# Hybrid attention / state-space block on eight cores: late bias loads by block, another order in the last attention pairs, and a last stage with merged gates, root and normed rows in smaller or earlier steps

## What was changed

- The biases of the late modulation rows are loaded one block of 512 at a time, behind the second weight item of each block, instead of all eight blocks behind the fourth item.
- In the pairs that project nothing ahead (the last ones), VectorE rounds the next pair's keys of the first head at step 1 and the maxima are placed at step 3; before, this was step 3 and step 4.
- VectorE splits 3 pieces beyond the one just used, and no longer a whole ring, before it multiplies and merges the gated branches; the second transposition of the merged rows is placed one piece sooner. The residual sums come after fewer splits.
- The row sum of squares goes through `Ln` and `Exp` on ScalarE, with the first half's sum as the bias from GpSimd; before, GpSimd added the halves and took the root.
- The normed rows are scaled, transposed and split in four quarters of 256 columns (banks 0, 1, 4, 5), no longer in two halves.
- TensorE makes three products with the identity into a free bank behind the output projection. Their result isn't used.

```diff
@@ -1290,19 +1290,19 @@
...
 
+def projects(p):
+
+    return p + AHEAD < PAIRS
+
...
 
-    ahead = [("proj", p + AHEAD, j) for j in range(NT // 2)] if p + AHEAD < PAIRS else [None] * (NT // 2)
+    ahead = [("proj", p + AHEAD, j) for j in range(NT // 2)] if projects(p) else [None] * (NT // 2)
     turns = [("turn", p + 1, j) for j in range(3)] if p + 1 < PAIRS else [None] * 3
...
-
-def max_step(p):
-
-    return 3 if p + AHEAD < PAIRS else 4
 
@@ -1366,7 +1366,8 @@
...
 
-        wkv_in, par_in, rows_in = sem("wkv_in"), sem("par_in"), sem("rows_in")
+        wkv_in, par_in = sem("wkv_in"), sem("par_in")
+        rows_in = [sem(f"rows_in{j}") for j in range(2)]
         wq_in = [sem(f"wq_in{j}") for j in range(QW // 512)]
@@ -1431,10 +1432,10 @@
...
                 sp.dma_start(late[:, i % LATE_RING].rearrange("p k n -> p (k n)"), io["w_late"][i]).then_inc(late_in[i % LATE_RING], 16)
-                if i == LATE_ITEMS - 1:
-                    sp.dma_start(modrows[:].rearrange("p b n -> p (b n)"), io["b_mod_late"].partition_broadcast(P)).then_inc(rows_in, 16)
-                if i % LATE_ITEMS == 0 and i // LATE_ITEMS < RAW_KEPT:
-                    n = i // LATE_ITEMS
+                n, j = divmod(i, LATE_ITEMS)
+                if j == 1:
+                    sp.dma_start(modrows[:, n], io["b_mod_late"][n * 512:(n + 1) * 512].partition_broadcast(P)).then_inc(rows_in[n % 2], 16)
+                if j == 0 and n < RAW_KEPT:
                     sp.dma_start(tail_raw[:, n], io["w_tail"][n]).then_inc(tail_in[n], 16)
@@ -1573,7 +1574,7 @@
...
                         jobs[name](*which)
-                    if p + 1 < PAIRS and x in (max_step(p), 5):
+                    if p + 1 < PAIRS and x in (3, 5):
                         maxima(p + 1, x // 5)
@@ -1802,8 +1803,7 @@
...
                 o = taken(dve, "late", n)
-                if n == 0:
-                    dve.wait_ge(rows_in, 16)
+                dve.wait_ge(rows_in[n % 2], 16 * (n // 2 + 1))
                 dve.tensor_tensor(modrows[:, n], o, modrows[:, n], ALU.add).then_inc(ev_v, 1)
@@ -1851,12 +1851,14 @@
...
                     empty(slots[0])
-                    if nxt and x == 3:
+                    if nxt and x == 3 and projects(p):
                         keys_rounded(p + 1, 0)
...
                         normed(p - 1)
+                    if nxt and x == 1 and not projects(p):
+                        keys_rounded(p + 1, 0)
                     if x < LATE_ITEMS:
@@ -1866,7 +1868,7 @@
...
                             queries_rounded(p + 1)
-                        if x == max_step(p):
+                        if x == 3:
                             maximum(p + 1, 0)
@@ -1965,7 +1967,8 @@
...
 RAW_KEPT = 6
-NORM_AHEAD = 3
+GATE_AHEAD = 3
+IDLE_PRODUCTS = 3
 WHOLE = 8
@@ -1985,6 +1988,9 @@
...
 TAIL = {x: n for n, x in enumerate(tail_order())}
+QUARTER = 256
+NORM_BANKS = (0, 1, 4, 5)
+SLICE_TURNS = HALVES + len(NORM_BANKS)
 TAIL_BANKS = {"ga": (2, 3), "gb": (4, 0), "wa": (1, 5), "wb": (6, 7), "wo": (2, 3)}
@@ -2011,14 +2017,15 @@
...
         hs = sb("hs", [P, 2, FS])
-        ss = sb("ss_e", [P, 3])
+        ss = sb("ss_e", [P, 5])
         ps = k.banks(st, "ps_e")
...
         sig_ok, prod_a, mg_ok, turned, thi, tlo = (sem(n) for n in ("sig_ok", "prod_a", "mg_ok", "turned", "thi", "tlo"))
-        x1_ok, sqr_ok, rs_ok, xn_ok = sem("x1_ok"), sem("sqr_ok"), sem("rs_ok"), sem("xn_ok")
+        x1_ok, sqr_ok, bias_ok, rs_ok, xn_ok = sem("x1_ok"), sem("sqr_ok"), sem("bias_ok"), sem("rs_ok"), sem("xn_ok")
+        chain_a = sem("chain_a")
         relu_ok, hs_ok, out_ok, stored = sem("relu_ok"), sem("hs_ok"), sem("out_ok"), sem("stored")
-        chain_v, chain_p = sem("chain_v"), sem("chain_p")
+        chain_v = sem("chain_v")
         shift2, scale2, gate1, gate2 = (modrows[:, 2 * j:2 * j + 2].rearrange("p b n -> p (b n)") for j in range(4))
@@ -2131,32 +2138,33 @@
...
                     matrix_piece("wb", 8, uu, half, i)
-            rows_of = [[half * 512 + j * P for j in range(4)] for half in range(HALVES)]
             for rows in range(2):
...
                     for i in (2 * rows, 2 * rows + 1):
-                        if (half, i) == (1, 1):
+                        if (half, i) == (1, 0):
                             pe.wait_ge(mg_ok, 2)
-                            turn(1, mg, 1, rows_of[1])
+                            turn(1, mg, 1, [512 + j * P for j in range(4)])
                         matrix_piece("wo", 4, mT, half, i)
-            for half in range(HALVES):
-                pe.wait_ge(xn_ok, half + 1)
-                turn(2 + half, mg, half, rows_of[half])
+            for _ in range(IDLE_PRODUCTS):
+                pe.matmul(ps[:, 7], ident, const[:, 0:512], start=True, stop=True)
+            for q, norm_bank in enumerate(NORM_BANKS):
+                pe.wait_ge(xn_ok, q + 1)
+                turn(HALVES + q, mg, norm_bank, [q * QUARTER, q * QUARTER + P])
 
...
                 for i in range(4):
-                    if s == 0 and i % 2 == 0:
-                        pe.wait_ge(tlo, 3 + i // 2)
+                    if s == 0:
+                        pe.wait_ge(tlo, HALVES + i + 1)
                     products([ps[:, 6 + s % 2]], h2, "w1", s, i, 2, i == 0, i == 3, 2 * i)
...
                 if s >= 2:
-                    pe.wait_ge(tlo, 4 + s - 1)
-                turn(4 + s, hs[:, s % 2], 2 + s % 2, [j * P for j in range(FS // P)])
+                    pe.wait_ge(tlo, SLICE_TURNS + s - 1)
+                turn(SLICE_TURNS + s, hs[:, s % 2], 2 + s % 2, [j * P for j in range(FS // P)])
 
@@ -2166,12 +2174,13 @@
...
                     turn_slice(s + 1)
-                pe.wait_ge(tlo, 4 + s + 1)
+                pe.wait_ge(tlo, SLICE_TURNS + s + 1)
                 for i in range(4):
...
         def _(act):
+            step = Chain(act, chain_a)
             next_hi = WHOLE
@@ -2191,7 +2200,7 @@
...
                 act.wait_ge(turned, n + 1)
-                act.activation(dst, ps[:, bank].rearrange("p (j n) -> p j n", n=P), ACT.Copy).then_inc(thi, 1)
+                act.activation(dst, ps[:, bank, 0:dst.shape[1] * P].rearrange("p (j n) -> p j n", n=P), ACT.Copy).then_inc(thi, 1)
 
@@ -2222,24 +2231,30 @@
...
                         act.activation(uu[0][:], uT[:], ACT.Copy).then_inc(st_hi, 1)
+            act.preload_act_table_set(LN_EXP)
             hi_before("wb", 1, 3)
+            turned_hi(0, mT[0][:, 0:4], 0)
+            hi_to(TAIL["wo", 0, 2] + 2)
+            turned_hi(1, mT[0][:, 4:8], 1)
             for half in range(HALVES):
-                turned_hi(half, mT[0][:, 4 * half:4 * half + 4], half)
-                hi_before("wo", 1, 0)
-            for half in range(HALVES):
-                hi_before("wo", 0, 3) if half == 0 else hi_to(TAIL["wo", 1, 3] + NORM_AHEAD)
+                hi_to(TAIL["w1", 0, half] + 1)
                 act.wait_ge(x1_ok, half + 1)
...
                 ins.then_inc(sqr_ok, 1)
-            for half in range(HALVES):
-                turned_hi(2 + half, h2[0][:, 4 * half:4 * half + 4], half)
+            act.wait_ge(sqr_ok, 2)
+            act.wait_ge(bias_ok, 1)
+            step(act.activation(ss[:, 3:4], ss[:, 1:2], ACT.Ln, bias=ss[:, 2:3], scale=1.0 / D))
+            act.activation(ss[:, 4:5], ss[:, 3:4], ACT.Exp, scale=-0.5).then_inc(rs_ok, 1)
+            hi_to(TAIL["w1", 0, 2] + 1)
+            for q, norm_bank in enumerate(NORM_BANKS):
+                turned_hi(HALVES + q, h2[0][:, 2 * q:2 * q + 2], norm_bank)
 
...
                 if s >= 2:
-                    act.wait_ge(turned, 4 + s - 1)
+                    act.wait_ge(turned, SLICE_TURNS + s - 1)
                 act.wait_ge(relu_ok, s + 1)
...
@@ -2303,18 +2318,15 @@
...
             for half in range(HALVES):
-                lo_before("wb", half, 7)
+                lo_to(TAIL["wb", half, 7] + 1 + GATE_AHEAD)
                 done(dve, "wb", half, 7)
...
                 dve.tensor_tensor(mg[:, cols], mg[:, cols], sig[:, 2 + half], ALU.add).then_inc(mg_ok, 1)
-                if half == 0:
-                    lo_before("wb", 1, 3)
-                else:
-                    lo_before("wo", 1, 0)
+                lo_to(TAIL["wb", 1, 3] + 1 + GATE_AHEAD if half == 0 else TAIL["wo", 0, 2] + 1)
                 turned_lo(half, mT[1][:, 4 * half:4 * half + 4], mT[0][:, 4 * half:4 * half + 4], half)
             for half in range(HALVES):
-                lo_before("wo", 0, 3) if half == 0 else lo_to(TAIL["wo", 1, 3] + NORM_AHEAD)
+                lo_to(TAIL["wo", 1, 3] + 1 if half == 0 else TAIL["w1", 0, 0] + 1)
                 done(dve, "wo", half, 3)
@@ -2323,16 +2335,28 @@
...
+
+            def normed(q):
+                cols = slice(q * QUARTER, (q + 1) * QUARTER)
+                dve.scalar_tensor_tensor(mg[:, cols], mg[:, cols], ss[:, 4:5], shift2[:, cols], ALU.mult, ALU.add).then_inc(xn_ok, 1)
+
+            def normed_lo(q):
```

(28 more changed lines are left out.)

## The computation

```python
mod_x = jnp.split(c_act @ w_mod[l] + b_mod[l], N_MOD, axis=-1)      # six blocks of 1024
...
def merge_branches(att, y_ssm, z, ga, gb, ssm_norm_g, w_proj_a, w_proj_b, w_out):
    ...
    merged = jax.nn.sigmoid(ga) * (att @ w_proj_a) + jax.nn.sigmoid(gb) * (u @ w_proj_b)
    return merged @ w_out

x = x + mod_x[2] * merge_branches(att_x, y_x, z_x, ga_x, gb_x, *merge_w)
hx2 = modulate(rmsnorm(x, norm2_g[l]), mod_x[3], mod_x[4])
x = x + mod_x[5] * (jnp.square(jax.nn.relu(hx2 @ w_mlp1[l])) @ w_mlp2[l])
```

## Baseline

| | before |
|---|---|
| median of 3 runs, us | 953.14 (952.62 to 953.29) |
| the profiled execution: time / span of its slowest core, us | 950.29 / 948.1 |
| spans of cores 0 to 7, us | 936.1, 945.7, 945.6, 939.9, 940.6, 947.9, 935.9, 948.1 |
| core 7: TensorE busy / VectorE busy / ScalarE busy / GpSimd busy | 93% / 69% / 49% / 46% |
| core 7, 783 to 842 us: TensorE busy, DMA share, GB/s | 52.41 of 59, 1.00, 326 |
| core 7, 842 to 850 us: TensorE busy, granted clock | 2.86 of 8, 0.65 |
| core 7, 850 to 870 us: TensorE busy, granted clock | 20.00 of 20, 0.88 |
| core 7, 870 to 930 us: TensorE busy, DMA share, GB/s | 60.00 of 60, 1.00, 340 |

### Profiler output for the unedited kernel

How to read it: one execution, slowest core, us unless ns; L and a number is a source line. 1 busy time by engine, 2 the same in 40 slices (tenths; PEclk the granted TensorE clock), 3 DMA queues, 4 the chain that set the end, 5 groups by cost and what they waited for, 6 DMA issues and landing times.

```text
span 948.1 us, 12897 instructions; the slowest of 8 cores (935.9 to 948.1 us)
## 1 busy us (share of the span) xinstructions
PE 881.0 (93%) x4895; PEld 717.5 (76%) x4895; DVE 650.3 (69%) x682; ACT 465.2 (49%) x785; POOL 439.0 (46%) x468
## 2 busy tenths in 40 slices
PE   5869979999999999999999999889998899959997
PEld 0348868789798797987978877678887767748886
DVE  0388877757387483774846747767778668878886
ACT  1344653234243342433334433876664557758884
POOL 0154244866777757777686675635455120000000
PEclk9979999999999999999999999999999999989999
DMA  8931301112011120121211303147344759999993
GB/s 252 326 112 28 118 25 66 46 45 89 23 63 50 45 90 23 26 86 45 68 28 39 90 0 113 31 151 250 114 178 132 244 167 329 326 327 320 337 330 148
DMA packets 36302, 125.10 MB, mean 132 GB/s; under 512 B 5610, under 2 KB 7058, under 8 KB 34962
## 3 DMA queue, kind: packets, MB, share of 16 engines
q1 hardware_dynamic: 33794, 120.29, 38.9%
q10 hardware_dynamic: 2448, 4.00, 1.3%
HBM read 123.07 MB, written 0.52 MB: 130 GB/s over the span
## 4 chain that ended last, share of the span: by engine, by line
PE 67%; DVE 11%; DMA 9%; POOL 7%; ACT 3%; issue 2%; SPq 0%; POOLq 0%; DVEq 0%; ACTq 0%
PE ps_ssd L601 28%; PE ps_e L2080 10%; POOL xw L1182 6%; PE ps_a L1506 3%; DMA raw_more<-in_w_tail 3%; PE ps_a L1518 3%; PE ps_ssd L677 3%; PE ps_ssd L663 3%; PE ps_ssd L623 2%; PE ps_a L1461 2%; DVE hT L309 2%; DMA tail_raw<-in_w_tail 2%; PE ps_norm L189 2%; DMA xt<-in_x 1%; PE ps_ssd L609 1%
## 5 line engine op out<-in xcount | busy, mean ns | idle before, releaser
L601 PE MATMUL ps_ssd<-hTH,wsH 128*128 128x512 f32 (+1 forms) x576 | 211.4, 367 | 0.0
L601 PE MATMUL ps_ssd<-hTL,wsH 128*128 128x512 f32 (+1 forms) x576 | 204.6, 355 | 0.0
L601 PE MATMUL ps_ssd<-hTH,wsL 128*128 128x512 f32 (+1 forms) x576 | 204.3, 355 | 0.0
L1040 DVE SCALAR_TENSOR_TENSOR cv<-pre,conv,cv 128x1280 f32<-128x1280 f32 x96 | 191.4, 1994 | 3.4
L114 POOL TENSOR_TENSOR wsL<-raw_s,wsH 128x1024 fp32r<-128x1024 f32 x41 | 107.5, 2630 | 44.4 <-ACT wsH L764 44.4
L601 PEld LDWEIGHTS ps_ssd<-hTH,wsL 128*128 128x128 f32 x576 | 109.3, 190 | 16.5 <-issue 1.7
L601 PEld LDWEIGHTS ps_ssd<-hTH,wsH 128*128 128x128 f32 x576 | 109.3, 190 | 16.4 <-issue 1.7
L601 PEld LDWEIGHTS ps_ssd<-hTL,wsH 128*128 128x128 f32 x576 | 109.1, 189 | 15.7
L1182 POOL TENSOR_TENSOR xw<-tk,W 128x256 f32<-128x256 f32 x110 | 104.9, 983 | 4.8 <-ACT tk L811 2.9
L1038 DVE TENSOR_SCALAR cv<-pre,conv 128x1280 f32<-128x1280 f32 x24 | 53.7, 2236 | 57.3 <-POOL pre L1155 57.3
L793 ACT ACTIVATE cv<-cv 128x1280 f32<-128x1280 f32 x24 | 30.5, 1272 | 89.2 <-DVE cv L1040 89.2
(11 more groups left out here) (285 smaller groups left out, 1827.3 us busy)
## 6 DMA issues: line engine op xcount, KB each, us to landing
tail_raw<-in_w_tail SPq DMA_DIRECT2D x58, 512.0 KB, 11.0
raw_more<-in_w_tail SPq DMA_DIRECT2D x48, 512.0 KB, 12.2
raw_s<-in_w_front SPq DMA_DIRECT2D x44, 512.0 KB, 3.6
late<-in_w_late SPq DMA_DIRECT2D x32, 512.0 KB, 4.7
wm<-in_w_mod SPq DMA_DIRECT2D x8, 1024.0 KB, 11.1
xt<-in_x SPq DMA_DIRECT2D x8, 512.0 KB, 12.5
wc<-in_w_c SPq DMA_DIRECT2D x8, 512.0 KB, 4.6
raw_more<-in_w_tail ACTq DMA_DIRECT2D x6, 512.0 KB, 8.1
```

The costliest lines, as they stand in the source:

```text
L601: ins = pe.matmul(o[:, 0:width], wp[a][:, kk], h[b][:, kk, tok:tok + width], start=kk == 0 and (a, b) == PARTS[0], stop=kk == KD - 1 and ( ...
L1040: ins = dve.scalar_tensor_tensor(out, tap_at(tap), cw[:, tap:tap + 1], out, ALU.mult, ALU.add)
```

## A guess before measuring

The weight stream was taken to cap TensorE's 5.0 us on core 7 at core 5's 2.2 us; with 1.2 us from the attention, the slowest core gains 3.4 us. Predicted 949.7 us, between 946.0 and 952.3.

## On the chip

New time over old: 0.9924, so faster.

The change took 945.60 us (median of 10) against 953.22 us of the kernel before on the same chip: 7.6 us less between the medians; ratio 0.9924, which is 0.76% faster, 95% interval 0.9907 to 0.9942. The forecast was 949.7 us: the direction was right, the size less than half of what was measured, and the time lies 0.4 us under the forecast's range. Medians count every execution and ratios only those that no lower clock on one die disturbed; on the three chips of the experiments TensorE's granted clock was lower in the last stage on some or all cores, before and with each edit alike, so there I compare stretches of single cores and say at which clock.

The account below looks back on a forecast made before the run.

Parts of the forecast that it names:

- the weight stream is the floor: Last stage: core 5's last weight piece, rounded, split and used, makes 940.5, a floor only 2.2 us below 942.71.
- The terms on core 7: Core 7's last stage up to the first MLP product: four savings, 2.3 + 0.7 + 0.8 + 1.2 = 5.0 us.
- the turned rows: Second half of the output projection, core 7: merging and turning before further splits gives back about 2.3 us of 2.79.
- the residual sum: Last stage, core 7: taking the first residual sum and its partner sooner gives about 0.7 us.
- the root: Last stage, core 7: two short ScalarE functions in place of GpSimd take about 0.8 us, 0.8 less.
- quarters instead of halves: Normed rows, core 7: quarters bring the first MLP product forward by about 1.2 us, part of it lost to splits.
- The idle products: Three idle products in the last stage may keep the clock up; counted as 0.5 us.
- the sum of 3.4: Slowest core: 2.2 us for the last stage plus 1.2 us for the two earlier parts.
- the attention's worth: Attention's end, which moves the stream: bias loads and earlier key rounding give 1.2 us together, as an estimate.
- The 2.2 us for the last stage: Last stage's gain on the slowest core, capped by core 5's floor 2.2 us below its result's read.
- The way to the other side: Last pairs: bias loads and earlier key rounding delay the whole stream by 6 us, to 955.5 us; slower overall: 0.07.

## Afterwards

### Why the direction was right and the size too small

**Main cause of the gain.** Two parts that add up: a last stage whose waits are shorter, up to where the weight stream ends, and an attention that ends sooner and so starts that stream sooner. On the second chip of the experiments, cores at full clock (granted clock 0.97 or more over the whole span) had a span 3.4 us shorter with the last stage's part alone, 1.4 us with the attention's part alone, and 5.5 us with both except the idle products (intervals 2.6 to 4.2, 0.5 to 2.4, 4.2 to 6.5). On the slowest core of each profiled execution the attention reaches the first gate product 3.2 us sooner (126.7 to 123.5 us from its first score product), and from there to the last product 3.5 us less pass (187.4 to 183.9); the attention began 2.4 us later, which leaves 4.3 us. In the mean of the eight cores the two are 2.7 and 1.0 us. How the rest of the 7.6 us between the medians divides isn't shown, as the profiled execution of before was 2.9 us faster than its median.

**That the weight stream is the floor: right.** The forecast capped the last stage's gain where the last piece is rounded, split and used. After the change all eight cores end 4.1 to 4.9 us behind their last landing (5.4 to 9.6 before), where at least a rounding of 1.06, a split of 1.23 and the products of a piece, 1.37, must lie. With half of each second-layer weight piece left out of the loads, and nothing else changed, the MLP took 91.3 to 92.8 us on cores at full clock, and TensorE never waited; with full loads, in the run of the change, it took 95.0 to 96.5 us. There the DMA share is 0.94 to 1.02 in every stretch from 850 to 925 us.

**The terms on core 7: right.** The forecast took 5.0 us off the way to the first MLP product, in four terms: 2.3 for the turned rows, 0.7 for the residual sum, 0.8 for the root and 1.2 for quarters instead of halves. That product came 4.8 us sooner behind the first gate product (93.6 to 88.8 us; 91.6 to 87.7 in the mean). The wait for the turned rows went from 2.79 us to none; the step from the end of the output projection to the first MLP product, where the other three terms lie (2.7 us), went from 7.8 to 5.4 us. The root took from 839.04 to 839.57, 0.5 us, where GpSimd had taken 1.6 with the signals around it.

**The idle products: 0.5 us, outside of the sum of 3.4.** The guess was that three products whose result isn't used may keep the clock up. They do: without them the granted clock fell to 0.50 on all eight cores, 1.2 to 3.6 us ahead of the first MLP product; with them it fell on 9 of 40 cores, and at the earliest 0.3 us ahead of that product. Where the weight loads were lighter, a core on which it did not fall had an MLP 1.5 us shorter (91.3 against 92.8). With full loads the stream sets the end, and no gain in time was measured.

**The failed step: the attention's worth.** The sum was 2.2 us for the last stage, cut off by the stream, and 1.2 us for the attention, 3.4 in all. The 1.2 stood there because rounding keys one job sooner doesn't shorten a late-weight load of 7.77 us on the chain of the slowest cores. Measured are 3.2 us from slowest to slowest core, 2.7 in the mean of the same two executions, and 1.4 (0.5 to 2.4) in the spans of the second chip: the term was a little small for an average core and 2 us small for the slowest. The earlier rounding shortens something else. In pair 5 of the eight pairs of heads, VectorE's cast of the second head's keys took 2.87 us instead of 0.82, since GpSimd's scaling of the keys of a later pair (2.33 us) began just before it; the row, the maxima and the next pair wait behind that cast. With the first head's maxima one step earlier VectorE gets there 0.9 us sooner and the cast takes 1.77. Of the 2.0 us that this gives in all, 1.7 are seen from one late row to the next, on every core, with the attention part alone as with the whole change, and not with the bias loads alone, where the cast stayed at 2.87. The long cast stands in the trace of before, once on each of the eight cores.

**And its worth on the late cores.** The slowest core counts, and what makes a core slow here is pair 6, where a late modulation load holds VectorE up (15.6 us on four cores before, 17.3 to 18.2 on the other four), and the first pair, which took up to 2.7 us longer on some. Over the profiled cores of the ten runs that have all or nothing of the attention part, the first score product lies 125.0 us ahead of the first gate product without the attention part (32 cores, upper quarter from 126.7 on) and 122.5 us with it (48 cores, upper quarter from 123.6 on): 2.5 us in the mean, 3.1 at the quarter where it counts. Why the late cores gain more than the fixed 1.7 us wasn't tried apart.

**The other term: a floor taken from one core.** The 2.2 us for the last stage were the slack of core 5 behind its last piece beyond what a piece needs. That core gave 1.7 (5.9 to 4.2 us). But core 7, as slow as core 5 before, had 9.6 us there and gave 4.8, and the last stage's part alone is worth 3.4 us. The floor itself moved too: core 5 won 5.2 us in the attention (127.5 to 122.3). A floor that is an event in time moves with whatever starts the stream.

**The way to the other side didn't happen.** The forecast's rival had the bias loads and the earlier rounding delay the stream by 6 us, to 955.5 us; 6 us on the 949.7 would be 955.7. The first gate product came 2.7 us sooner in the mean, not later.

**What stays open.** From the first gate product to the last landing the stream took 179.2 us in the mean after the change and 177.5 before, at a DMA share of 1.00 in both. With the last stage's part alone it took 176.4. The whole change lies 0.5 us behind the kernel before at the 24th landing and 1.6 us at the 28th. That eight cores streaming at once slow each other is a guess.

### What to carry to other kernels

Where a saturated stream ends just ahead of the last product, split every saving in two: what starts the stream sooner counts in full, what only shortens an engine's wait counts up to the slack behind the last landing. Read that slack on every core, not on the slowest one, and then ask which core will be slowest afterwards. Before an order change is put at next to nothing, look for single instructions of the group that take several times their median: a median of 0.82 and a longest of 2.87 us was the whole fixed gain of one half of this change. What is put in to hold the clock pays only where no stream sets the end.

### What the runs showed of the hardware that I had not expected

A float32 cast of VectorE from SBUF to SBUF and a GpSimd product do not share the time, they queue. Core 7 before, then after; GpSimd's scaling and VectorE's cast, which share no data:

```profile
729.84 2.33 POOL L1906 TENSOR_TENSOR kst<-kn,ssk 128x1280 f32<-128x1280 f32 x1
...
729.98 2.87 DVE L1786 CAST KH<-KT 96x1280 fp32r<-96x1280 f32 x1
```
```profile
730.55 1.77 DVE L1787 CAST KH<-KT 96x1280 fp32r<-96x1280 f32 x1
...
731.60 2.91 POOL L1908 TENSOR_TENSOR kst<-kn,ssk 128x1280 f32<-128x1280 f32 x1
```

Before, GpSimd starts first and keeps its 2.33 us, the median of all eight scalings, and the cast ends 0.68 us behind it, at 732.85. After, the cast begins while a shorter GpSimd product runs, which ends at 731.64, and takes 1.77 us; the scaling begins ahead of the cast's end and takes 2.91 us instead of 2.33. The Trainium skill (SBUF — State Buffer, "Who interferes with whom") states that a VectorE cast, where it runs in a mode that uses two ports, contends with GpSimd for one shared port pair, and that the later of the two fully blocks. The trace agrees on the blocking: 2.87 us is 2.19 of waiting and 0.68 of work, and a cast with nothing in its way took 0.82. It doesn't tell the mode.

Three products whose result isn't used kept TensorE's clock from falling to 0.50 across a gap of 5.4 us: without them it fell on all eight cores ahead of the MLP.

From 4 us behind the first MLP product on the granted clock was 1.00 on all eight cores in the run of the change, and 0.81 on up to six of eight on the second chip, with the same instructions in the MLP; then its 95 us became 105, more than the whole change is worth.
